# Reordering the head of a hybrid decoder layer and moving the last tiles' local logits to earlier steps

## What was changed

Another order at the head, other steps for the last tiles' logits.

At the head, x's tiles 4 to 7 load, are squared and are transposed between the first five projections of s = 0, and the first five of s = 1 follow at once; u, v, sv and z of s = 0 come after them. The loads of those tiles stand on GpSimd's queue ahead of most weight pieces, the memory tiles' loads move there from SyncE's queue, and SyncE's small constants wait until x's eighth tile is normalised. Memory tiles are squared between u's columns and transposed between v's. All exponentials of the head (the bias table, tiles 0 and 1, all four memory pairs of s = 0) run in one batch on ScalarE ahead of z's columns 0 to 3. The memory's keys and values use other PSUM banks and its transposed copy another buffer. The causal mask and the window mask arrive once instead of repeated, and b_s arrives repeated over the partitions instead of being spread by a matmul. A Gelu on four columns stands first on ScalarE. At the tail the steps 22 and 23 take two tiles' logits each (24 and 25, then 26 and 27), and the steps 24 to 27 take those of tile k + 4.

```diff
@@ -27,8 +27,8 @@
 G_U = (8, 9, 10, 13)
 G_Z = (18, 19, 20, 21, 14, 15, 16, 17)
 
-PRO = ([(0, j) for j in (0, 1, 2, 3, 5) + G_U] + [(1, j) for j in (0, 1, 2, 3, 5)] + [(0, j) for j in G_V]
-       + [(0, j) for j in (7, 14, 15, 16, 17, 18, 19, 20, 21)] + [(1, 4)])
+PRO = ([(s, j) for s in (0, 1) for j in (0, 1, 2, 3, 5)] + [(0, j) for j in G_U + G_V + (7,)]
+       + [(0, j) for j in G_Z[4:8] + G_Z[0:4]] + [(1, 4)])
...
 def logits_tiles(k):
 
-    return {LAST - 1: (LAST + 1, LAST + 2), LAST: (LAST + 3, LAST + 4)}.get(k, (k + 2, None))
+    if k >= LAST - 3:
+        return k + 4, None
+    return {LAST - 5: (LAST - 3, LAST - 2), LAST - 4: (LAST - 1, LAST)}.get(k, (k + 2, None))
...
@@ -103,10 +105,10 @@
     vgcol_d = din("vgcol", [P, 4])
     vbcol_d = din("vbcol", [P, 4])
     wsT_d = din("wsT", [P, 512])
-    cmask_d = din("cmask", [P, 512])
-    bsrow_d = din("bsrow", [1, 512])
+    cmask_d = din("cmask", [P, P])
+    bsb_d = din("bsb", [P, 512])
     ebias_d = din("ebias", [P, 1024])
-    emask_d = din("emask", [P, 1024])
+    emask_d = din("emask", [P, 256])
...
@@ -269,17 +275,16 @@
         q.dma_start(out=gpre[:], in_=gpre_d).then_inc(d_gpre, 16)
         for n in range(1, 4):
             load_x(q, n)
+
+        q.wait_ge(v_xs, 8)
         q.dma_start(out=gmem[:], in_=gmem_d).then_inc(d_gmem, 16)
-        for i in range(4):
-            load_xa(q, 8 + i, mem_d[i * P:(i + 1) * P, :])
         q.dma_start(out=wsT_f, in_=wsT_d).then_inc(d_wsT, 16)
         q.dma_start(out=cmask_f, in_=cmask_d).then_inc(d_cmask, 16)
-        q.dma_start(out=bsrow, in_=bsrow_d).then_inc(d_bsrow, 16)
-        q.dma_start(out=vbcol[:], in_=vbcol_d).then_inc(d_vbcol, 16)
+        q.dma_start(out=emask_f, in_=emask_d).then_inc(d_emask, 16)
         q.dma_start(out=EBT[:], in_=ebias_d).then_inc(d_ebias, 16)
         q.dma_start(out=esink[:], in_=sinks_d).then_inc(d_sinks, 16)
-        for h in range(2):
-            q.dma_start(out=tA[h][:], in_=emask_d[:, h * 512:(h + 1) * 512]).then_inc(d_emask[h], 16)
+        q.dma_start(out=bsb, in_=bsb_d).then_inc(d_bsb, 16)
+        q.dma_start(out=vbcol[:], in_=vbcol_d).then_inc(d_vbcol, 16)
         load_x(q, 8)
         q.dma_start(out=gpreb[:], in_=gpreb_d).then_inc(d_gpreb, 16)
         q.dma_start(out=vgcol[:], in_=vgcol_d).then_inc(d_vgcol, 16)
...
@@ -498,60 +501,53 @@
 
             q.wait_ge(v_wsm, 1)
             q.wait_ge(g_ones, 1)
-            q.wait_ge(d_bsrow, 16)
-            q.wait_ge(v_hT, 12)
-            q.matmul(out=bk[B_D][:], lhsT=ones_f, rhs=wsm, start=True, stop=True)
-            q.matmul(out=bk[B_S1][:], lhsT=ones_f[0:1, :], rhs=bsrow, start=True, stop=True).then_inc(p_bias, 1)
+            q.matmul(out=bk[B_D][:], lhsT=ones_f, rhs=wsm, start=True, stop=True).then_inc(p_bias, 1)
 
         q.wait_ge(v_ident, 1)
         for ja in range(4):
             transposes(ja)
-        for j in (0, 1, 2, 3, 5):
-            project(0, j)
-        project(0, G_U[0])
-        project(0, G_U[1])
+        project(0, 0)
+        project(0, 1)
         transposes(4)
-        project(0, G_U[2])
+        project(0, 2)
         transposes(5)
-        project(0, G_U[3])
+        project(0, 3)
+        project(0, 5)
         transposes(6)
         transposes(7)
         for j in (0, 1, 2, 3, 5):
             project(1, j)
-        for j in G_V:
+        for j in G_U:
+            project(0, j)
+        for i, j in enumerate(G_V):
+            transposes(8 + i)
             project(0, j)
         project(0, G_SV)
-        project(0, G_Z[4])
-        project(0, G_Z[5])
-        transposes(8)
-        transposes(9)
-        project(0, G_Z[6])
-        transposes(10)
-        project(0, G_Z[7])
-        transposes(11)
+        for c in range(4, 8):
+            project(0, G_Z[c])
+        spatial_bias()
+        window_logits(0)
         mem_kv(0)
+        project(0, G_Z[0])
+        mem_logits(0, 0)
+        project(0, G_Z[1])
+        mem_logits(0, 1)
         mem_kv(1)
-        project(0, G_Z[0])
-        project(0, G_Z[1])
-        window_logits(0)
+        mem_logits(0, 2)
         project(0, G_Z[2])
-        mem_logits(0, 0)
+        mem_logits(0, 3)
+        window_logits(1)
         project(0, G_Z[3])
-        mem_logits(0, 1)
-        spatial_bias()
         project(1, G_V[0])
         for k in range(-1, LAST + 1):
             g, n = step_groups(k), k + 1
             w0, w1 = logits_tiles(k)
-            window_logits(w0)
+            if k >= 0:
+                window_logits(w0)
             project(*g[0])
             spatial(n)
-            if k < 0:
-                mem_logits(0, 2)
             project(*g[1])
-            if k < 0:
-                mem_logits(0, 3)
-            else:
+            if k >= 0:
                 mem_logits(k // 4 + 1, k % 4)
                 out_project(k, 0)
             if w1 is not None:
...
@@ -675,51 +671,53 @@
             q.activation(out=junk[:, 0:512], in_=out_bank(n, half)[:], func=AF.Square, scale=1.0 / 32,
                          accum_out=ss2[n % 2][:, half:half + 1]).then_inc(a_sq2, 1)
 
-        for ja in range(4):
+
+        q.wait_ge(g_mh, 1)
+        q.activation(out=warm[:], in_=mhalf[:], func=AF.Gelu_apprx_tanh)
+        for ja in range(6):
             square(ja)
-        for j in (0, 1, 2, 3, 5):
-            project(0, j)
-        for i in range(4):
-            square(4 + i)
-            project(0, G_U[i])
+        project(0, 0)
+        project(0, 1)
+        square(6)
+        project(0, 2)
+        square(7)
+        project(0, 3)
+        project(0, 5)
         for j in (0, 1, 2, 3, 5):
             project(1, j)
+        for i, j in enumerate(G_U):
+            project(0, j)
+            square(8 + i)
         for t in range(4):
             project(0, G_V[t])
-        square(8)
         project(0, G_SV)
-        square(9)
-        project(0, G_Z[4])
-        square(10)
-        project(0, G_Z[5])
-        square(11)
-        project(0, G_Z[6])
-        project(0, G_Z[7])
-        mem_k(0)
-        mem_k(1)
-        project(0, G_Z[0])
-        project(0, G_Z[1])
+        for c in range(4, 8):
+            project(0, G_Z[c])
+
         q.wait_ge(d_ebias, 16)
         q.activation(out=EBT[:], in_=EBT[:], func=AF.Exp).then_inc(a_const, 1)
         q.wait_ge(d_sinks, 16)
         q.activation(out=esink[:], in_=esink[:], func=AF.Exp).then_inc(a_const, 1)
-        window_exp(0, 0)
-        window_exp(0, 1)
+        for kv in range(2):
+            window_exp(0, kv)
+        mem_k(0)
         mem_exp(0, 0)
         mem_exp(0, 1)
-        project(0, G_Z[2])
-        project(0, G_Z[3])
+        mem_k(1)
+        mem_exp(0, 2)
+        mem_exp(0, 3)
+        for kv in range(2):
+            window_exp(1, kv)
+        for c in range(4):
+            project(0, G_Z[c])
         project(1, G_V[0])
         square(seq_x(8))
         for k in range(-1, LAST + 1):
             g, n = step_groups(k), step_tile(k)
             w0, w1 = logits_tiles(k)
-            window_exp(w0, 0)
-            window_exp(w0, 1)
-            if k < 0:
-                mem_exp(0, 2)
-                mem_exp(0, 3)
-            else:
+            if k >= 0:
+                window_exp(w0, 0)
+                window_exp(w0, 1)
                 mem_exp(k // 4 + 1, k % 4)
...
@@ -914,55 +913,54 @@
         normalise(4)
         normalise(5)
         hT_out(4)
+        hT_out(5)
         normalise(6)
-        hT_out(5)
+        hT_out(6)
         normalise(7)
-        hT_out(6)
         hT_out(7)
-        stats(0)
-        stats(1)
-        vhat_out(0)
-        vhat_out(1)
-        stats(2)
-        stats(3)
-        vhat_out(2)
-        vhat_out(3)
         q.wait_ge(d_gmem, 16)
         normalise(8)
         normalise(9)
         hT_out(8)
         normalise(10)
         hT_out(9)
+        stats(0)
         normalise(11)
         hT_out(10)
+        stats(1)
+        vhat_out(0)
         hT_out(11)
+        stats(2)
+        vhat_out(1)
+        stats(3)
+        vhat_out(2)
+        vhat_out(3)
+        q.wait_ge(d_wsT, 16)
+        q.wait_ge(d_cmask, 16)
+        q.tensor_tensor(out=wsm.rearrange("p (g c) -> p g c", g=4), in0=wsT_f.rearrange("p (g c) -> p g c", g=4),
+                        in1=cmask_f.unsqueeze(1).to_broadcast([P, 4, P]), op=ALU.mult).then_inc(v_wsm, 1)
+        q.wait_ge(v_wsm, 1)
+        q.tensor_copy(out=wsT_bf[:], in_=wsm).then_inc(v_wsT, 1)
+        q.wait_ge(p_bias, 1)
+        q.wait_ge(d_vbcol, 16)
+        q.wait_ge(d_bsb, 16)
+        for g in range(4):
+            gs = slice(g * P, (g + 1) * P)
+            r = q.scalar_tensor_tensor(out=biasA[:, gs], in0=bk[B_D][:, gs], scalar=vbcol[:, g:g + 1], in1=bsb[:, gs],
+                                       op0=ALU.mult, op1=ALU.add)
+        r.then_inc(v_bias, 1)
+        q.wait_ge(a_const, 1)
+        q.wait_ge(d_emask, 16)
+        mask = emask_f.rearrange("p (j c) -> p j c", j=2).unsqueeze(2).to_broadcast([P, 2, 2, P])
+        for h in range(2):
```

(115 more changed lines are left out.)

## What the kernel has to compute

```python
def reference(x, mem, pre_norm_g, ..., w_out):            # x (16, 2048, 1024), mem (16, 256, 1024), one layer
    h = rms_norm(x, pre_norm_g)
    a_u, a_v, sq, sk, sv, mq, z = split(h @ w_in)         # 512, 512, 256, 128, 128, 256, 1024 columns
    # gated part: v normalised in 4 groups of 128, mixed causally inside chunks of 128 positions
    y_a = gelu(a_u) * (einsum('gts,bnsgc->bntgc', tril(w_s), norm(gelu(a_v))) + b_s)
    # attention in a window of 128, 4 query heads on 2 key heads, a relative bias and a sink per head
    y_b = softmax_with_sink(sq @ sk.T / 8 + bias[dist]) @ sv
    # attention into 256 memory tokens, 4 heads of 64
    mk, mv = split(rms_norm(mem, mem_norm_g) @ w_mem_kv)
    y_c = softmax(mq @ mk.T / 8) @ mv
    y = concat([y_a, y_b, y_c]) * silu(z)
    return x + rms_norm(y @ w_out, post_norm_g)
```

## Baseline

| what | value |
|---|---|
| time, median of 3 runs | 552.12 us (551.27 to 554.2) |
| the profiled execution's own time | 551.76 us |
| span of its slowest core (8 cores: 547.0 to 550.2) | 550.2 us |
| TensorE matmul busy | 502.4 us, 91% of the span |
| VectorE busy | 356.1 us, 65% |
| ScalarE busy | 337.1 us, 61% |
| GpSimd busy | 158.8 us, 29% |
| TensorE busy from 100 to 520 us | 408.81 of 420.00 us |
| TensorE busy from 520 to 530 us | 6.85 of 10.00 us |

### Its profile

How to read it: one execution, slowest core, us unless ns; L and a number is a source line. 1 busy time by engine, 2 the same in 40 slices (tenths; PEclk the granted TensorE clock), 3 DMA queues, 4 the chain that set the end, 5 groups by cost and what they waited for, 6 DMA issues and landing times.

```text
span 550.2 us, 11750 instructions; the slowest of 8 cores (547.0 to 550.2 us)
## 1 busy us (share of the span) xinstructions
PE 502.4 (91%) x3224; PEld 245.2 (45%) x3224; DVE 356.1 (65%) x990; ACT 337.1 (61%) x578; POOL 158.8 (29%) x257
## 2 busy tenths in 40 slices
PE   1788798898999999999999999999999999998874
PEld 1344363443454444544454445444454445443331
DVE  2341743567656876688557855687668857776685
ACT  4152615677567767776677756786678755685522
POOL 3630610223313421234223431342123412332131
PEclk9999979799999999999999999999999999998999
DMA  7999994341654444445542574344434342222234
GB/s 184 155 244 214 220 228 100 97 128 43 172 103 114 134 135 135 116 135 136 134 134 61 123 175 104 97 136 134 135 117 135 96 95 78 79 77 77 78 120 187
DMA packets 43121, 71.09 MB, mean 129 GB/s; under 512 B 27953, under 2 KB 28081, under 8 KB 42162
## 3 DMA queue, kind: packets, MB, share of 16 engines
q1 hardware_dynamic: 41042, 59.34, 38.2%
q0 software_dynamic: 2016, 11.01, 11.0%
HBM read 56.18 MB, written 16.78 MB: 133 GB/s over the span
## 4 chain that ended last, share of the span: by engine, by line
PE 71%; DVE 8%; issue 7%; ACT 5%; DMA 4%; POOL 3%; SPq 1%; DVEq 0%; POOLq 0%; ACTq 0%
PE bk L325 34%; PE bk L493 16%; PE bk L332 8%; PE bk L341 3%; PE bk L419 2%; DMA sb_gpost<-gpost 2%; DVE sb_vhat L812 2%; DVE sb_xs L770 1%; ACT sb_junk L596 1%; POOL sb_rs L1039 1%; DMA sb_xa<-x 1%; DVE sb_tO L886 1%; PE bk L462 1%; PE bk L408 1%; PE bk L471 1%
## 5 line engine op out<-in xcount | busy, mean ns | idle before, releaser
L325 PE MATMUL bk<-sb_hT,sb_win_bf 128*128 128x512 bf16 x1088 | 260.4, 385 | 4.0 <-DVE sb_hT L780 3.2
L325 PEld LDWEIGHTS bk<-sb_hT,sb_win_bf 128*128 128x128 bf16 x1088 | 101.0, 99 | 113.3 <-issue 14.1
L493 PE MATMUL bk<-sb_wout_bf,sb_yT 128*128 128x512 bf16 x512 | 121.8, 381 | 7.4 <-DVE sb_tO L886 5.5
L1047 POOL TENSOR_TENSOR sb_yT<-sb_tA,sb_gu 128x512 bf16<-128x512 f32 x32 | 50.2, 1570 | 91.8 <-DVE sb_tA L831 80.5
L493 PEld LDWEIGHTS bk<-sb_wout_bf,sb_yT 128*128 128x128 bf16 x512 | 47.2, 98 | 66.2 <-issue 15.8
L886 DVE TENSOR_TENSOR sb_tO<-bk,sb_gpost 128x512 f32<-128x512 f32 x64 | 43.9, 686 | 45.2 <-ACT sb_junk L675 43.0
L675 ACT ACTIVATE sb_junk<-bk 128x512 bf16<-128x512 f32 x64 | 38.2, 597 | 52.8 <-PE bk L493 49.6
L332 PE MATMUL bk<-sb_win_bf,sb_hT 128*128 128x512 bf16 x256 | 60.1, 380 | 0.0
L892 DVE SCALAR_TENSOR_TENSOR sb_xd<-sb_tO,sb_r,sb_xd 128x1024 f32<-128x1024 f32 x32 | 41.1, 1284 | 13.9 <-POOL sb_r L1059 10.7
L841 DVE TENSOR_TENSOR sb_E<-sb_E,sb_EBT 128x512 bf16<-128x512 f32 (+1 forms) x64 | 44.8, 741 | 0.1
L831 DVE SCALAR_TENSOR_TENSOR sb_tA<-bk,sb_vgcol,sb_biasA 128x128 f32<-128x128 f32 x128 | 36.0, 343 | 7.4 <-PE bk L431 7.4
(11 more groups left out here) (85 smaller groups left out, 586.5 us busy)
## 6 DMA issues: line engine op xcount, KB each, us to landing
sb_xd<-x SPq DMA_DIRECT2D x32, 512.0 KB, 4.1
out<-sb_xd SPq DMA_DIRECT2D x32, 512.0 KB, 2.9
sb_xa<-x SPq DMA_DIRECT2D x28, 512.0 KB, 5.0
sb_win_bf<-win POOLq DMA_DIRECT2D x4, 1024.0 KB, 27.0
sb_xa<-x POOLq DMA_DIRECT2D x4, 512.0 KB, 16.2
sb_xa<-mem SPq DMA_DIRECT2D x4, 512.0 KB, 18.5
sb_wout_bf<-wout POOLq DMA_DIRECT2D x2, 1024.0 KB, 17.3
sb_wmem_bf<-wmem POOLq DMA_DIRECT2D x1, 1024.0 KB, 23.2
```

Source lines behind the costliest of these rows:

```text
L325: r = q.matmul(out=o[:], lhsT=win_cols(k, col, P), rhs=hT[s % 2][:, k, :], start=(k == 0), stop=(k == 7))
L493: r = q.matmul(out=o[:], lhsT=yT[n % 3][:, k, :], rhs=wout_bf[half][:, k, :], start=(k == 0), stop=(k == 7))
L1047: q.tensor_tensor(out=yT[n % 3][:, 0:4, :], in0=tA[n % 2][:].rearrange("p (g c) -> p g c", g=4), in1=gu[s % 2][:, :, t * P:(t + 1) * P], o ...
```

## Expected

TensorE was taken as the bound, busy 91% of the span, idle mostly at the two ends. About 13 us of gains less five given back left eight: 552 - 8.5 = 543.5 us, range 538 to 550.

## Timing with the edit

The kernel needs nearly the same time, 0.33% more.

The changed kernel takes 554.28 us (median of 20 runs, 551.53 to 570.89) against 551.97 us before in the same rounds (20 runs). Leaving out the 8 runs of the changed kernel in which a die was held at a lower clock, its median is 553.65 us and the ratio 1.0033, 95% interval 1.002 to 1.0046: slower by 0.33%, about 1.8 us, where 8.5 us less were forecast.

A forecast was written before the change was run, and what follows sets the result against it.

The forecast's parts named there:

- the tail: Steps 26 and 27: out-scaling and transpose waits spread out, some 4.5 us saved; steps 22 and 23 give back about 1 us.
- the named gains: Waits and clock loss removed at head and tail: about 3, some 3, about 2.2 and some 4.5 us; together about 13.
- the named losses: Given back: 2 us for the second weight piece, 2 us for z's evictions, about 1 us in steps 22 and 23.
- x's second four tiles: Head: TensorE's waits of 1.51 us for the last tile and 1.65 us for its transposed copy vanish, about 3 us.
- The memory's transposes: Head: squaring memory tiles between u's columns removes the 3.38 us wait, some 3 us; about 2.2 us of clock returns.
- The batch of exponentials: Head: the z groups' evictions wait for the whole batch of exponentials, an estimated loss of 2 us.
- The late weight piece: Head: the second weight piece queues behind two x tiles, an estimated loss of 2 us.
- The strongest way to the other side: Late transfers hold ScalarE's evictions 10 to 12 us, the clock falls again: about 555 us; slower overall given 0.08.

## Looking back

### Why the prediction was wrong

**The main cause.** The change took one wait out of the head, the memory tiles', and paid for it with two of its own orders. First, VectorE's new list takes the transposed copy of x's seventh tile before it normalises the eighth, where the list before had it the other way round; that copy needs transposes that stand behind two projections on TensorE. Second, ScalarE's one batch of exponentials stands ahead of z's evictions. TensorE waits at both places and runs at a lower granted clock behind them. With these two orders put back and all else of the change kept, the kernel took 548.05 us, 0.54% less than before (ratio 0.9946, interval 0.9924 to 0.9968), where the change as it stood was 0.33% slower. Forecast (8.5 us less) and measurement (1.8 us more) lie some 10 us apart: the two orders account for 4.8 us, and the tail, of which 3.5 us net were expected and nothing came, for another 3.5. The rest, some 2 us, no run separates; the other parts of the change were not tried alone. In the sum itself the named gains less the named losses are 7.7 us, and 8.5 were taken.

**x's second four tiles: "about 3 us should go". Wrong, the step that failed.** TensorE's two waits for the last of these tiles, 1.51 and 1.65 us, were to vanish because the tiles come earlier. The prediction looked at when they are loaded, squared and transposed, and not at VectorE's list. VectorE of the changed kernel, slowest core, start, duration, operation and [idle before, releaser]:

```profile
28.87 0.75 DVE L759 TENSOR_SCALAR sb_xs<-sb_xa,sb_rrA 128x1024 bf16<-128x1024 f32 x1
31.63 1.23 DVE L778 TENSOR_TENSOR sb_hT<-bk,sb_gpre 128x1024 bf16<-128x1024 bf16 x1 [2.01 <-PE bk L317]
32.77 0.74 DVE L759 TENSOR_SCALAR sb_xs<-sb_xa,sb_rrA 128x1024 bf16<-128x1024 f32 x1
```

VectorE idles 2.01 us for the seventh tile's transposes and only then, at 32.77, normalises the eighth, whose scale GpSimd had finished at 30.82 (start 30.28, 0.54 long). TensorE waited 2.25 us for it and 1.58 us for the copy, against 1.51 and 1.65 before. With those two lines alone swapped back on VectorE the first wait fell to between 0 and 1.63 us and the kernel to 550.36 us, 3.1 us below the changed one. The wait for the copy, 1.65 us before, stayed in every run, at 1.58 to 2.09 us.

**The memory's transposes: "3 us more", and "2.2 us" of clock. Right at that place.** TensorE had waited 3.38 us for the first memory tile, and the clock had fallen behind it. That wait is gone, and the granted clock from 60 to 80 us is 1.00 on all eight cores, where each fell there before. The reason given, that ScalarE squares these tiles late, was only part of it. Kernel before, slowest core, first memory tile on ScalarE, GpSimd and VectorE:

```profile
60.99 1.05 ACT L596 ACTIVATE sb_junk<-sb_xa 128x1024 bf16<-128x1024 f32 x1
...
65.11 0.66 POOL L1030 TENSOR_TENSOR sb_rrA<-sb_rrA,sb_mhalf 128x1 f32<-128x1 f32 x1
...
66.16 0.75 DVE L761 TENSOR_SCALAR sb_xs<-sb_xa,sb_rrA 128x1024 bf16<-128x1024 f32 x1
```

The square was done by 62.13, but GpSimd's scale stood behind those of the v columns, and VectorE's normalisation behind the v columns' copies. The change moved the memory tiles forward on all three engines, and v's copies now stand behind them on VectorE: ScalarE waits for a buffer of v, and TensorE 1.54 us for ScalarE, on all eight cores, and about as long wherever the new head was profiled.

```profile
67.25 0.60 ACT L605 ACTIVATE sb_gv<-bk 128x512 f32<-128x512 f32 x1 [2.98 <-DVE sb_vhat L810]
```

The clock's cost came back elsewhere too. From 30 to 40 us the mean granted clock is 0.69 to 0.90 on seven of the eight cores, where it was 1.00 on all before (three had fallen to 0.83 between 40 and 50 us). From 90 to 100 us it is 0.66 to 0.83 on all; before, seven cores fell to 0.66 to 0.83 ten us later. Of TensorE's two levels, 1.2 and 2.4 GHz, such a mean is a mix. Between two cores of one execution the price can be read off: 72 equal matmuls behind the 1.58 us wait took 15.70 us, 218 ns each, at a steady granted 1.00, and 18.29 us on the slowest core, where the clock had fallen. The Trainium skill, TensorE: Matmul & The Clock Gate, section "Wait — 56ns, not 53.3ns?", states 215.7 ns from start to start at full clock and 426.7 ns at half for this width; the 218 ns agree, and the eight matmuls in 3.57 us behind the 3.27 us wait, 446 ns each, lie near the other figure.

**The batch of exponentials: "2 us". Mis-sized.** z's evictions were to wait 2 us for the batch. ScalarE of the changed kernel, slowest core:

```profile
89.74 1.08 ACT L660 ACTIVATE sb_Em<-bk 128x512 bf16<-128x512 f32 x2 [1.07 <-PE bk L422]
91.49 1.08 ACT L649 ACTIVATE sb_E<-bk 128x512 f32<-128x512 f32 x2 [0.67 <-PE bk L413]
92.59 1.28 ACT L616 ACT_TABLE_LOAD   x1
93.89 1.57 ACT L616 ACTIVATE sb_sztmp<-bk 128x512 bf16<-128x512 f32 x3
...
102.44 1.05 ACT L592 ACTIVATE sb_junk<-sb_xa 128x1024 bf16<-128x1024 f32 x1
```

VectorE, same core:

```profile
104.88 1.28 DVE L768 SCALAR_TENSOR_TENSOR sb_xs<-sb_xa,sb_rrA,sb_gpreb 128x1024 bf16<-128x1024 f32 x1 [5.46 <-POOL sb_rrA L1028]
106.09 1.12 DVE L829 SCALAR_TENSOR_TENSOR sb_tA<-bk,sb_vgcol,sb_biasA 128x128 f32<-128x128 f32 x4
```

z's first three results are evicted from 93.89 us on, behind the last exponential and a table load of 1.28 us, and TensorE's fourth z projection cannot start until the first one's bank is free: 3.27 us. With 1.14 us for the memory's keys behind the bias table's exponential and 1.32 us before tile 1's logits that is 5.73 us of waiting for ScalarE. Behind it TensorE waits 1.25 and 1.72 us for VectorE, which had idled 5.46 us for GpSimd's scale of x's ninth tile, whose square (102.44) stands on ScalarE behind the late evictions; and step 0 grew from 13.91 to 14.86 us. The order of before had waits for ScalarE too, however, of 1.52 and 2.73 us. With the split order back (z's first two columns evicted before the exponentials, tile 1's and half of the memory's later, on all three engines) the waits for VectorE are gone, a wait of 3.23 us for ScalarE stands again, and the kernel took 550.81 us, 2.9 us less. So the batch against the split order costs 2.9 us, not 2, and a long wait for ScalarE belongs to both orders. The Trainium skill, ScalarE: Activation LUTs, section "Table sets: the hidden batching unit", advises to do all calls of one set together; the batch did save two loads (6 instead of 8 up to tile 1's mixing matmuls), and here it cost time, as evictions of another set waited behind it.

**The tail: "some 4.5 us leave the path", "about 1 us stays". Wrong in both sizes.** The two tiles' extra logits were to leave steps 26 and 27, with three waits of 3.80 us together; the forecast took 4.5. These steps became 4.32 us shorter in the mean of the cores, but part of that was a fall of the clock on six cores. It came back later on four, behind these steps, where the kernel then took 0.72 us more in the mean. Steps 22 and 23 became 3.55 us longer, not 1: in step 23 ScalarE does the extra exponentials, a square, and a table load of 1.28 us before it evicts the step's first projection, and TensorE waits 1.55 us for it. With the tail part alone put back the kernel took 553.13 us (ratio 1.0026, interval 1.0009 to 1.0042), the same as the changed one within the noise. Moving the doubled tiles moved their cost.

**The late weight piece: "2 us". About right on some cores.** The second weight piece was to come 2 us late. TensorE waited for a weight transfer at 26 to 28 us on five cores, 2.01, 1.15, 1.15, 0.47 and 0.39 us, and not at all on the slowest; before, no core waited for one there. The strongest way to the other side, transfers falling behind by 10 to 12 us, did not come: with both orders put back and the loads left as changed the kernel was faster than before.

**Why slower and not equal.** Over the 12 runs behind the ratio, the mean span of the cores is 549.2 us and that of the slowest 551.8; in 30 runs of the kernel before, from the experiments' rounds, 547.9 and 550.1. So 1.4 of the 1.7 us are a loss of all cores, and the wider spread between them (5.2 us instead of 4.6) adds the rest. The profiled execution misleads here: its spans lie 7.4 us apart, the most of the twelve, and its mean is only 0.5 us above before. Within it the extremes go with the clock: 544.7 us at a mean granted 0.996, 552.1 us at 0.982.

### What to carry to other kernels

When a producer chain is moved earlier, walk it through every engine's list, not only through loads and the first engine: one line in VectorE's list held the moved tile behind a copy that was not ready, and cost 3.1 us. Where extra work leaves a crowded step, read what the receiving step's evictions wait for before calling it free; here 3.55 us were paid for 4.32. And before calls of one activation table are grouped, look at what stands behind the group; here two loads of 1.28 us were saved, and the order cost 2.9 us.

### What the runs showed of the hardware

A short pause can be followed by a slower stretch, and need not be: waits of 2.25 and 1.58 us with eight short transposes between them were followed on seven of eight cores by a lower granted clock (mean 0.69 to 0.90 from 30 to 40 us), and the next 72 matmuls took 17.0 to 18.6 us. On the eighth core the same list with the same waits was followed by no fall, and they took 15.70 us. At the head's start 16 matmuls took 6.29 us with a granted 1.00 in the profile's column, so that column did not show that slowness.
